# Dense projections of a gated hybrid decoder layer: row block by row block over all column tiles

## Chip, cores and metric

The kernel runs on all 8 cores of one Trainium2 chip. Each core takes one of the 8 prompts (2048 positions) and 16 of the 128 samples (8 positions each); no core waits for another. The metric is device microseconds of the slowest core.

## What is computed

One decoder layer on channels-first activations, for the prompt and for the samples with the same weights:

```
h = RMSNorm(x)*(1+scale1)+shift1 ;  z = h @ w_in      # 1024 -> 6656 channels
A: conf_v*sigmoid(conf_g) -> causal conv, width 31 -> LayerNorm -> swish -> w_conf_out
B: conv, width 4 -> block-diagonal gates r, i -> linear scan over positions
   -> * gelu(rnn_gate) -> w_rnn_out                   # 1280 -> 1024
x += gate1 * ((sigmoid(mgA)*A + sigmoid(mgB)*B) @ w_out)
h = RMSNorm(x)*(1+scale2)+shift2 ; u = h @ w_up       # 1024 -> 6144
x += gate2 * ((gelu(conv3(u_gate)) * conv3(u_value)) @ w_down) ; final RMSNorm
```

The modulation (shift, scale, gate) is silu(c) @ w_ada + b_ada. New convolution and scan states are outputs too.

## The kernel before

Channels lie on the 128 partitions, positions along the free dimension. The 2048 prompt positions are done in two passes of 1024, each as two column tiles of 512; pass 0 has a third tile of 128 columns, the samples (`pass_tiles`). So pass 0 has tiles of 512, 512 and 128 columns and pass 1 has two of 512.

A projection has one slab of weights for each 128 output channels: `kc` blocks of 128x128, one for each 128 input channels (a row block). GpSimd loads slabs into a ring of 8 buffers `WB` (L1123), in the order in which TensorE uses them, and a buffer comes free when the last matmul of its slab has ended. Every matmul has its own weight load. A slab's outputs, one PSUM bank for each column tile, are made tile by tile: all 8 matmuls of tile 0 into one bank, then all of tile 1, then those of the sample tile. That is `proj` (matmul L369), and written out by itself for the gates (L503), for w_rnn_out (L555, two half slabs of 5 blocks into the same banks) and for w_up (L581).

`bank(freed, event)` gives out the 8 PSUM banks in turn and waits for whoever had to read the bank's last contents. Who that is stands in `freed`: ScalarE copies or applies a function (`rx_a` L668, `gelu_a` L672, `sigm_a` L696, `gate_a` L711, `mga_a` L766, `up_a` L783), VectorE multiplies (`u_v` L930 and L926, `ya_v` L1000 and L1008, `x_v` L863). Two banks are held out of the turn while the LayerNorm sums are open (from t0 to t7 below), so that the ring has six then.

A GLU pair, called v and g here (token v, `vg`), matters most. Its value slab v is made first and its gate slab g next; ScalarE turns g into a tanh (GT, L696), and only then does VectorE multiply it with v (US, L930; L926 for the samples) and so free the banks of v. In pass 0 eight tiny matmuls for the modulation follow in a bank of their own (`adaln`, L379).

The work of the mixing stage is a string written out by hand (`mix_plan`), which all engines walk. Tokens: r rnn input and gate (slabs rx and hg), k conv of width 4, v GLU pair, u its VectorE part, G gates (slabs rg and ig), S root, X scan, m and a the merge gates, c and t conv of width 31 and its LayerNorm sums, l LayerNorm, o w_rnn_out, C w_conf_out. TensorE's part of it is

```
r0 m0 r2 r3 G0 r4 v0 G1 v1 r5 v2 r6 G2 G3 r7 c0 v3 r8 r9 G4 v4 m1 G5 m2 c1 t0 m3 v5 t1
G6 c2 G7 t2 c3 m4 v6 t3 m5 c4 G8 v7 t4 m6 G9 c5 c6 t5 m7 c7 t6 t7 a0 a1 a2 ...
```

The w_out projection and the last group of w_down go through `sweep` (L420), which takes tile 0 of all slabs first. The feed-forward part (`pairs_plan`) alternates w_up slabs (L581), the width-3 conv by diagonal matmuls (L600) and w_down (L369). `rms_ch` (L394) sums squares.

Of the kernel before, what the change touches and what calls it, by code (L numbers as in the profile page):

```python
# [26 lines left out]
GF = 4  # L27
# [120 lines left out]
def build(nc, dram, counts, dry):  # L148
# [42 lines left out]
    RX = alloc("RX", [128, 10, 3 + TP + NS * 11], BF16)  # L191
# [14 lines left out]
    PSB = [nc.alloc_psum_tensor("psb%d" % i, [128, 512], F32).ap() for i in range(8)]  # L206
# [32 lines left out]
    with contextlib.ExitStack() as stk:  # L239
# [96 lines left out]
        def pe_program(e):  # L336
# [24 lines left out]
            def proj(name, key, ref, kc, rhs, ready, tiles, freed):  # L361
                wt, m = slab(ref, kc)
                for ct in tiles:
                    ev = (name,) + key + (ct.idx,)
                    b = bank(freed, *ev)
                    counts.bank[ev] = b
                    for k in range(kc):
                        ready(k, ct)
                        ins = e.matmul(PSB[b][:, 0:ct.cn], lhsT=wt[:, k, :], rhs=rhs(k, ct), start=(k == 0), stop=(k == kc - 1))  # L369
                    ins.then_inc(*mm.up(*ev))  # L370
                mm.also("slab", m)

            def adaln(fc):
# [69 lines left out]
            for p in range(NPASS):  # L443
# [31 lines left out]
                for what, i in mix_plan():  # L475
                    if what == "rx" and i == 0:
                        got = [slab(("w_in", o + j), 8) for j in (0, 1) for o in (16, 26)]
                        for ct in tiles:
                            for j in (0, 1):
                                rx_tile("rx", j, *got[2 * j], ct, rx_a)  # L480
                                rx_tile("hg", j, *got[2 * j + 1], ct, gelu_a)
                            if p > 0 and ct.idx == 0:
                                for old in pass_tiles(p - 1)[1:]:
                                    rms("nf", p - 1, old)
                    elif what == "rx" and i >= 2:
                        proj("rx", (p, i), ("w_in", 16 + i), 8, hr, h1_ready, tiles, rx_a)
                        proj("hg", (p, i), ("w_in", 26 + i), 8, hr, h1_ready, tiles, gelu_a)
                    elif what == "vg":
                        proj("v", (p, i), ("w_in", i), 8, hr, h1_ready, tiles, u_v)
                        proj("g", (p, i), ("w_in", 8 + i), 8, hr, h1_ready, tiles, sigm_a)  # L490
                        if p == 0:
                            adaln(16 + i)
                    elif what == "gates":
                        for name in ("rg", "ig"):
                            wt, m = slab(("w_" + name, i), 3)
                            kl = KLIST[i]
                            for ct in tiles:
                                ev = (name, p, i, ct.idx)
                                b = bank(gate_a, *ev)
                                counts.bank[ev] = b  # L500
                                for t, k in enumerate(kl):
                                    w.wait_ge(*conv4_v.at(p, k, ct.idx))
                                    ins = e.matmul(PSB[b][:, 0:ct.cn], lhsT=wt[:, t, :], rhs=ct.halo_r(RX, k, 3, 0), start=(t == 0), stop=(t == len(kl) - 1))  # L503
                                ins.then_inc(*mm.up(*ev))
                            mm.also("slab", m)
                    elif what == "cv":
                        b = bank(conv_a, p, i)
                        counts.bank[("conv", p, i)] = b
                        w.wait_ge(*cw_v.at(p, i))
                        w.wait_ge(*halo_p.at("u", p))  # L510
                        w.wait_ge(*u_in[i // 4].at(p))
                        for a in range(NT):
                            ins = e.matmul(PSB[b][:, 0:NPH], lhsT=CW[:, i % NCW, 4 * a:4 * a + 4, :], rhs=UP[:, i, a:a + NPH], start=(a == 0), stop=(a == NT - 1))  # L513
                        if p == 0:
                            w.wait_ge(*halo_p.at("old"))
                            w.wait_ge(*s_in[i // 4].at())
                            for a in range(NT):
                                o = NB + NPH + NS * a
                                ins = e.matmul(PSB[b][:, NPH:ncol], lhsT=CW[:, i % NCW, 4 * a:4 * a + 4, :], rhs=UP[:, i, o:o + 2 * NS], start=(a == 0), stop=(a == NT - 1))
                        ins.then_inc(*mm.up("conv", p, i))  # L520
                    elif what == "st":
                        if i == 0:
                            bs = bank(mean_a, p)
                            bq = bank(var_v, "var", p)
                            held.update((bs, bq))
                            counts.bank[("sum", p)] = bs
                            counts.bank[("sumsq", p)] = bq
                            w.wait_ge(*idn_in.at())
                        for g in (2 * i, 2 * i + 1):
                            w.wait_ge(*conv_a.at(p, g))  # L530
                            ins = e.matmul(PSB[bs][:, 0:ncol], lhsT=OB, rhs=UP[:, g, 0:ncol], start=(g == 0), stop=(g == 31))
                            if g == 31:
                                ins.then_inc(*mm.up("sum", p))
                            w.wait_ge(*sq_a.at("c", p, i))
                            ins = e.matmul(PSB[bq][:, 0:ncol], lhsT=OB, rhs=SQC[:, i % 2, g % 2, 0:ncol], start=(g == 0), stop=(g == 31))
                        ins.then_inc(*sqmm.up("c", p, i))
                        if i == 15:
                            held.difference_update((bs, bq))
                    elif what == "mgb":
                        proj("mgb", (p, i), ("w_in", 44 + i), 8, hr, h1_ready, tiles, mgb_a)  # L540
                        if p == 0:
                            adaln(24 + i)
                    elif what == "ro":
                        bo = {}
                        for ct in tiles:
                            ev = ("ro", p, i, ct.idx)
                            bo[ct.idx] = bank(ya_v, *ev)
                            counts.bank[ev] = bo[ct.idx]
                        for half in range(2):
                            wt, m = slab(("w_ro", i, half), 5)  # L550
                            for ct in tiles:
                                for k in range(5):
                                    j = 5 * half + k
                                    w.wait_ge(*hg_v.at(p, j))
                                    ins = e.matmul(PSB[bo[ct.idx]][:, 0:ct.cn], lhsT=wt[:, k, :], rhs=ct.flat2(HG, j), start=(j == 0), stop=(j == 9))  # L555
                                ins.then_inc(*mm.up("ro" if half else "ro0", p, i, ct.idx))
                            mm.also("slab", m)
                        if p == 0:
                            adaln(32 + i)
                    elif what == "mga":  # L560
                        proj("mga", (p, i), ("w_in", 36 + i), 8, hr, h1_ready, tiles, mga_a)
                        if p == 0:
                            adaln(40 + i)
                    elif what == "co":
                        proj("co", (p, i), ("w_co", i), 8, vr, v_ready, tiles, ya_v)

                sweep("wo", (p,), [("w_out", f) for f in range(8)], 8, lambda k, ct: ct.flat2(YA, k), ya_ready, tiles, x_v, "n2", p)
                for what, q, i in pairs_plan():
                    if what == "proj":
                        got = {}  # L570
                        for half, k2, ct in up_chunks(q, i, tiles):
                            c = 24 * half + q * GF + k2
                            if c not in got:
                                got[c] = slab(("w_up", c), 8)
                            wt, m = got[c]
                            ev = ("up", p, c, ct.idx)
                            b = bank(up_a, *ev)
                            counts.bank[ev] = b
                            for k in range(8):
                                h2_ready(k, ct)  # L580
                                ins = e.matmul(PSB[b][:, 0:ct.cn], lhsT=wt[:, k, :], rhs=hr(k, ct), start=(k == 0), stop=(k == 7))  # L581
                            ins.then_inc(*mm.up(*ev))
                            mm.also("slab", m)
# [935 lines left out]
```

## Times and profile before

| | |
|---|---|
| median of 3 runs | 1600.26 us (1599.69 to 1792.55) |
| profiled execution | 1588.91 us |
| its span, slowest core (6) | 1587.3 us; the other cores 1571.2 to 1582.7 |
| TensorE busy | 1448.0 us (91%) |
| VectorE, ScalarE, GpSimd busy | 938.3, 664.2, 338.1 us |
| mean granted TensorE clock | 0.970 (all cores 0.970 to 0.974) |

Times in rows are microseconds from the start of the span; "mean" is nanoseconds of one instruction. Rows of a timeline merge neighbouring instructions of one kind: start, how long until the last has ended, engine, line, what is written from what, the number, and in brackets the idle time before and what ended it. Ends of matmuls are modelled, with some 0.16 us of draining at the end.

### The profile page before, as it was taken

How to read it: one execution, taken by the hardware profiler on the slowest of the kernel's cores; microseconds unless marked ns; L12 is line 12 of the kernel's file. 1: busy time of each engine (PE TensorE's matmuls, PEld its weight loads, DVE VectorE, ACT ScalarE, POOL GpSimd, SP SyncE). 2: the span in 40 equal slices, each digit the busy share in tenths (PEclk: the TensorE clock that was granted, in tenths of full speed). 3: DMA queues.
4: the chain of work that ended last, by engine and by line, in shares of the span. 5: the costliest groups of instructions: out<-in, count | busy, mean ns of one | idle time of the engine just before them, and what ended most of it. 6: DMA issues, size and time to landing. Idle time of an engine off the chain costs nothing.

```text
span 1587.3 us, 27214 instructions; the slowest of 8 cores (1571.2 to 1587.3 us)
## 1 busy us (share of the span) xinstructions
PE 1448.0 (91%) x8476; PEld 727.8 (46%) x8476; DVE 938.3 (59%) x1467; ACT 664.2 (42%) x1158; POOL 338.1 (21%) x835
## 2 busy tenths in 40 slices
PE   2567999999998999999998799998999899999994
PEld 1233556665544455555543344455544344444441
DVE  2449788877657353353345698888766634443345
ACT  3324667667004423322335456675710433223323
POOL 3024222113201222122220132213111121222120
PEclk9988999999998999999999799999999999999997
DMA  9573646449984243343351485434486424443342
GB/s 187 107 90 63 99 65 99 72 76 177 163 212 74 44 68 41 54 71 43 49 110 21 105 166 94 76 61 68 73 151 130 68 38 63 70 72 48 52 71 109
DMA packets 114408, 138.82 MB, mean 87 GB/s; under 512 B 24016, under 2 KB 65136, under 8 KB 114272
## 3 DMA queue, kind: packets, MB, share of 16 engines
q0 software_dynamic: 74064, 101.43, 43.5%
q1 hardware_dynamic: 40208, 35.67, 7.9%
q8 instruction: 75, 1.23, 0.3%
q14 instruction: 61, 0.50, 0.1%
HBM read 213.96 MB, written 12.32 MB: 143 GB/s over the span
## 4 chain that ended last, share of the span: by engine, by line
PE 80%; DVE 6%; DMA 6%; issue 4%; ACT 2%; POOL 1%; DVEq 0%; SPq 0%; ACTq 0%; POOLq 0%
PE psb L369 32%; PE psb L581 21%; PE psb L600 8%; PE psb L420 4%; PE psb L555 4%; PE psb L513 4%; PE psb L503 3%; DVE GT L823 2%; DMA X<-xT 2%; DMA WB<-w_co 2%; DMA WB<-w_ada 1%; PE psb L394 1%; DVE STAT L906 1%; DMA WPH<-w_ph 1%; ACT SQ L626 1%
## 5 line engine op out<-in xcount | busy, mean ns | idle before, releaser
L581 PE MATMUL psb<-H,WB 128*128 128x512 bf16 (+1 forms) x1920 | 367.2, 350 | 6.2 <-DVE H L832 4.5
L369 PE MATMUL psb<-H,WB 128*128 128x512 bf16 (+1 forms) x1920 | 360.8, 347 | 0.4 <-DVE US L930 0.4
L581 PEld LDWEIGHTS psb<-H,WB 128*128 128x128 bf16 x1920 | 173.9, 98 | 193.1 <-issue 15.7
L369 PEld LDWEIGHTS psb<-H,WB 128*128 128x128 bf16 x1920 | 172.8, 98 | 180.8 <-issue 1.6
L1057 DVE SCALAR_TENSOR_TENSOR GV<-psb,PV,FT 128x512 bf16<-128x512 f32 (+1 forms) x120 | 78.0, 669 | 286.1 <-ACT FT L795 270.5
L783 ACT ACTIVATE UPB<-psb 128x512 bf16<-128x512 f32 (+1 forms) x240 | 123.2, 532 | 254.1 <-PE psb L581 230.7
L863 DVE SCALAR_TENSOR_TENSOR X<-psb,MOD,X 128x512 f32<-128x512 f32 x224 | 164.6, 749 | 109.8 <-PE psb L369 65.1
L795 ACT ACTIVATE FT<-psb,PV 128x512 f32<-128x512 f32 (+1 forms) x120 | 74.3, 623 | 186.8 <-PE psb L600 182.0
L369 PE MATMUL psb<-GV,WB 128*128 128x512 bf16 (+1 forms) x800 | 148.7, 347 | 0.0
L600 PE MATMUL psb<-UPB,DG 128*128 128x512 bf16 (+1 forms) x720 | 141.3, 348 | 1.3 <-POOL UPB L1227 1.3
L1123 POOL DMA_DIRECT2D WB<-w_in x104 | 55.9, 538 | 296.0 <-PE psb L369 102.9
L626 ACT ACTIVATE SQ<-X 128x512 bf16<-128x512 f32 (+1 forms) x104 | 52.8, 548 | 136.2 <-DVE X L863 63.8
L1123 POOL DMA_DIRECT2D WB<-w_dn x96 | 50.6, 528 | 267.6 <-PE psb L581 237.9
L369 PEld LDWEIGHTS psb<-GV,WB 128*128 128x128 bf16 x800 | 71.7, 98 | 75.5
L600 PEld LDWEIGHTS psb<-UPB,DG 128*128 128x128 bf16 x720 | 65.4, 97 | 70.8 <-issue 2.6
L394 PE MATMUL psb<-SQ,ONES 128*128 128x512 bf16 (+1 forms) x120 | 45.5, 413 | 56.4 <-ACT SQ L626 53.9
L1123 POOL DMA_DIRECT2D WB<-w_up x96 | 50.7, 528 | 192.2 <-PE psb L369 85.0
L936 DVE TENSOR_TENSOR CW<-IDN,WPH 128x1152 bf16<-128x1152 bf16 x64 | 82.6, 1354 | 5.6 <-PE psb L513 3.9
L503 PE MATMUL psb<-RX,WB 128*128 128x512 bf16 (+1 forms) x260 | 55.0, 362 | 24.5 <-DVE RX L910 12.5
L555 PE MATMUL psb<-HG,WB 128*128 128x512 bf16 (+1 forms) x400 | 75.6, 347 | 0.5 <-ACT X L766 0.5
L513 PE MATMUL psb<-UP,CW 128*128 128x256 bf16 x576 | 71.3, 276 | 5.2 <-ACT UP L723 5.1
L906 DVE SCALAR_TENSOR_TENSOR STAT<-RX,PV,STAT 128x512 f32<-128x512 bf16 (+1 forms) x100 | 67.1, 671 | 10.6
(137 smaller groups left out, 1713.5 us busy)
## 6 DMA issues: line engine op xcount, KB each, us to landing
WB<-w_in POOLq DMA_DIRECT2D x104, 256.0 KB, 4.8
WB<-w_up POOLq DMA_DIRECT2D x96, 256.0 KB, 4.7
X<-xT SPq DMA_DIRECT2D x48, 256.0 KB, 11.3
WB<-w_ada POOLq DMA_DIRECT2D x48, 256.0 KB, 7.0
WB<-w_dn POOLq DMA_DIRECT2D x96, 128.0 KB, 2.9
yT<-X SPq DMA_DIRECT2D x32, 256.0 KB, 2.3
WB<-w_ro POOLq DMA_DIRECT2D x32, 160.0 KB, 4.7
UP<-US SPq DMA_DIRECT2D x64, 64.0 KB, 3.7
```

What stands on the lines that cost most here:

```text
L369: ins = e.matmul(PSB[b][:, 0:ct.cn], lhsT=wt[:, k, :], rhs=rhs(k, ct), start=(k == 0), stop=(k == kc - 1))
L503: ins = e.matmul(PSB[b][:, 0:ct.cn], lhsT=wt[:, t, :], rhs=ct.halo_r(RX, k, 3, 0), start=(t == 0), stop=(t == len(kl) - 1))
L513: ins = e.matmul(PSB[b][:, 0:NPH], lhsT=CW[:, i % NCW, 4 * a:4 * a + 4, :], rhs=UP[:, i, a:a + NPH], start=(a == 0), stop=(a == NT - 1))
L555: ins = e.matmul(PSB[bo[ct.idx]][:, 0:ct.cn], lhsT=wt[:, k, :], rhs=ct.flat2(HG, j), start=(j == 0), stop=(j == 9))
L581: ins = e.matmul(PSB[b][:, 0:ct.cn], lhsT=wt[:, k, :], rhs=hr(k, ct), start=(k == 0), stop=(k == 7))
L600: ins = e.matmul(PSB[b][:, 0:ct.cn], lhsT=DG3[:, dk, 3 * half + tap, :], rhs=ct.halo_r(UPB, sl, 2, tap), start=(tap == 0), stop=(tap == 2))
L783: e.activation(out=ct.halo_w(UPB, ub + GF * half + k2, 2), in_=ps(ct, "up", p, c, ct.idx), func=AF.Copy).then_inc(*up_a.up("up", p, c, ct. ...
L863: e.scalar_tensor_tensor(out=xv, in0=ps(ct, *event), scalar=modp(ct, sec, f), in1=xv, op0=ALU.mult, op1=ALU.add).then_inc(*x_v.up(*event))
L906: e.scalar_tensor_tensor(out=ct.tmp(tb), in0=ct.halo_r(RX, i, 3, tap), scalar=pv("wrc", i * 4 + tap), in1=ct.tmp(tb), op0=ALU.mult, op1=AL ...
L936: e.tensor_tensor(out=CW[:, i % NCW, :, :], in0=MASK.unsqueeze(1).to_broadcast([128, NT * 4, 32]), in1=WPH[:, i, :].unsqueeze(2).to_broadc ...
L1057: e.scalar_tensor_tensor(out=ct.flat(GV, gb + i), in0=ps(ct, "cv", p, q, i, ct.idx), scalar=pv("bfd", 24 + q * GF + i), in1=ct.tmp(fa), op ...
L1123: e.dma_start(out=WB[:, m % NWB, 0:kc * 128], in_=src).then_inc(*slab_in[m % NWB].up(m))
```

## The change

In `proj`, in the gates, in w_rnn_out and in w_up (all slabs but the first pairs (0,0) and (0,1), which keep tile order) the two inner loops change places. A slab first takes the banks of all its tiles. Then the row blocks go one after the other, each over all tiles in turn, so that three banks (two in pass 1) are open at a time. The number of matmuls and of weight loads is the same. Each tile's "done" is signalled in the last row block. `sweep`, `rx_tile` (r0) and the convs keep their order.

```diff
@@ proj
                 for ct in tiles:
                     ev = (name,) + key + (ct.idx,)
-                    b = bank(freed, *ev)
-                    counts.bank[ev] = b
-                    for k in range(kc):
+                    counts.bank[ev] = bank(freed, *ev)
+                for k in range(kc):
+                    for ct in tiles:
+                        ev = (name,) + key + (ct.idx,)
                         ready(k, ct)
-                        ins = e.matmul(PSB[b][:, 0:ct.cn], lhsT=wt[:, k, :], rhs=rhs(k, ct), start=(k == 0), stop=(k == kc - 1))
-                    ins.then_inc(*mm.up(*ev))
+                        ins = e.matmul(PSB[counts.bank[ev]][:, 0:ct.cn], lhsT=wt[:, k, :], rhs=rhs(k, ct), start=(k == 0), stop=(k == kc - 1))
+                        if k == kc - 1:
+                            ins.then_inc(*mm.up(*ev))
@@ gates: the same exchange, with w.wait_ge(*conv4_v.at(p, k, ct.idx)) ahead of each matmul
@@ ro
-                            for ct in tiles:
-                                for k in range(5):
-                                    j = 5 * half + k
-                                    w.wait_ge(*hg_v.at(p, j))
+                            for k in range(5):
+                                j = 5 * half + k
+                                w.wait_ge(*hg_v.at(p, j))
+                                for ct in tiles:
                                     ins = e.matmul(PSB[bo[ct.idx]][:, 0:ct.cn], lhsT=wt[:, k, :], rhs=ct.flat2(HG, j), start=(j == 0), stop=(j == 9))
-                                ins.then_inc(*mm.up("ro" if half else "ro0", p, i, ct.idx))
+                                    if k == 4:
+                                        ins.then_inc(*mm.up("ro" if half else "ro0", p, i, ct.idx))
@@ w_up
-                        for half, k2, ct in up_chunks(q, i, tiles):
+                        if (q, i) != (0, 0):
+                            for half in (0, 1) if (q, i) != (0, 1) else ():
+                                c = 24 * half + q * GF + i
+                                proj("up", (p, c), ("w_up", c), 8, hr, h2_ready, tiles, up_a)
+                        for half, k2, ct in up_chunks(q, i, tiles) if (q, i) == (0, 0) else ():
```

## Rows read from the trace of the kernel before

**Rows 1.** Windows: us; PE, PEld, DVE, ACT, POOL busy (x); clock; DMA share; GB/s.
```profile
161.00:372.00 211.00, 208.78 (x1771) 126.67 (x1768) 169.02 (x246) 143.46 (x254) 50.87 (x91) 1.00 0.58 84
525.00:820.00 295.00, 295.00 (x1814) 152.18 (x1813) 127.65 (x261) 91.69 (x183) 64.53 (x245) 1.00 0.41 62
1260.00:1545.00 285.00, 285.00 (x1317) 128.65 (x1316) 113.96 (x169) 86.48 (x138) 60.49 (x184) 1.00 0.41 59
```
**Rows 2.** Chain that ended last: two w_up slabs, pass 0 and pass 1.
```profile
527.16 7.80 PE psb L581 x48
...
1267.45 6.91 PE psb L581 x32
```
**Rows 3.** Timeline of TensorE: LayerNorm sums, two banks in turn.
```profile
252.16 0.28 PE L531 MATMUL psb<-UP,IDN 128*128 128x288 bf16 x1
252.28 0.28 PE L535 MATMUL psb<-SQC,IDN 128*128 128x288 bf16 x1
```
**Rows 4.** Timelines of TensorE, ScalarE, VectorE: pair v5 (pass 0), then G6.
```profile
257.24 7.96 PE L369 MATMUL psb<-H,WB 128*128 128x512 bf16 x48
...
266.76 3.13 PE L503 MATMUL psb<-RX,WB 128*128 128x512 bf16 x18 [0.37 <-DVE US L930]
...
263.12 0.60 ACT L696 ACTIVATE GT<-psb 128x512 f32<-128x512 f32 x1 [5.01 <-PE psb L369]
...
263.83 1.07 DVE L930 SCALAR_TENSOR_TENSOR US<-GT,psb 128x512 bf16<-128x512 f32 x1 [2.91 <-ACT GT L696]
265.55 1.07 DVE L930 SCALAR_TENSOR_TENSOR US<-GT,psb 128x512 bf16<-128x512 f32 x1 [0.65 <-ACT GT L696]
266.52 0.44 DVE L926 SCALAR_TENSOR_TENSOR US<-GT,psb 128x64 bf16<-128x64 f32 x2
```
**Rows 5.** Timelines of ScalarE and VectorE: pair v6, where the tiles come in a burst.
```profile
293.36 1.28 ACT L696 ACT_TABLE_LOAD   x1 [1.80 <-PE psb L369]
294.65 1.25 ACT L696 ACTIVATE GT<-psb 128x512 f32<-128x512 f32 x3
...
295.36 2.03 DVE L930 SCALAR_TENSOR_TENSOR US<-GT,psb 128x512 bf16<-128x512 f32 x2 [2.46 <-ACT GT L696]
```
**Rows 6.** Timelines of VectorE and TensorE: pair v2 (pass 0), then r6.
```profile
177.43 1.07 DVE L930 SCALAR_TENSOR_TENSOR US<-GT,psb 128x512 bf16<-128x512 f32 x1 [0.66 <-ACT GT L696]
...
177.13 7.96 PE L369 MATMUL psb<-H,WB 128*128 128x512 bf16 x48
```
**Rows 7.** Timeline: VectorE on pair v0, and gates G1 behind it on TensorE.
```profile
148.35 2.01 DVE L930 SCALAR_TENSOR_TENSOR US<-GT,psb 128x512 bf16<-128x512 f32 x2
...
149.54 3.94 PE L503 MATMUL psb<-RX,WB 128*128 128x512 bf16 x15 [11.63 <-DVE US L930]
```
**Rows 8.** Timelines: ScalarE on gates G3, TensorE on r7.
```profile
192.72 2.92 ACT L711 ACTIVATE X<-psb,HB 128x512 f32<-128x512 f32 x6
...
190.88 7.96 PE L369 MATMUL psb<-H,WB 128*128 128x512 bf16 x48
```
**Rows 9.** Timelines of TensorE on a1 and of ScalarE on a0.
```profile
349.99 4.06 PE L369 MATMUL psb<-H,WB 128*128 128x512 bf16 x24
...
351.97 1.26 ACT L766 ACTIVATE X<-psb 128x512 f32<-128x512 f32 x3 [4.02 <-PE psb L369]
```
**Rows 10.** Timelines, pass 1: VectorE on pair v0, TensorE from v1 on.
```profile
946.45 2.08 DVE L930 SCALAR_TENSOR_TENSOR US<-GT,psb 128x512 bf16<-128x512 f32 x2
...
947.79 27.79 PE L369 MATMUL psb<-H,WB 128*128 128x512 bf16 x128
```
**Rows 11.** Timeline of VectorE: last w_conf_out slab of pass 0, tile 0.
```profile
458.89 1.05 DVE L1017 TENSOR_TENSOR YA<-YA,GT 128x512 bf16<-128x512 bf16 x1
```
**Rows 12.** Waits of TensorE, modulation after v6: us in total, times, longest.
```profile
PE psb L379 <- DVE US L930: 1.1, 1, 1.1
```
**Rows 13.** Timeline of TensorE: w_conf_out slabs after a wait of 4.90 us.
```profile
440.43 10.76 PE L369 MATMUL psb<-V,WB 128*128 128x512 bf16 x48 [4.90 <-DMA WB<-w_co]
```
**Rows 14.** Groups by line and form: the 128-column tile in proj; busy, mean ns.
```profile
L369 PE MATMUL psb<-H,WB 128*128 128x128 bf16 x384 | 29.3, 219 | 0.0
```

More of the change, by code:

```diff
@@ L498, in pe_program @@
                                 ev = (name, p, i, ct.idx)
-                                b = bank(gate_a, *ev)
-                                counts.bank[ev] = b
-                                for t, k in enumerate(kl):
+                                counts.bank[ev] = bank(gate_a, *ev)
+                            for t, k in enumerate(kl):
+                                for ct in tiles:
+                                    ev = (name, p, i, ct.idx)
                                     w.wait_ge(*conv4_v.at(p, k, ct.idx))
-                                    ins = e.matmul(PSB[b][:, 0:ct.cn], lhsT=wt[:, t, :], rhs=ct.halo_r(RX, k, 3, 0), start=(t == 0), stop=(t == len(kl) - 1))
-                                ins.then_inc(*mm.up(*ev))
+                                    ins = e.matmul(PSB[counts.bank[ev]][:, 0:ct.cn], lhsT=wt[:, t, :], rhs=ct.halo_r(RX, k, 3, 0), start=(t == 0), stop=(t == len(kl) - 1))
+                                    if t == len(kl) - 1:
+                                        ins.then_inc(*mm.up(*ev))
                             mm.also("slab", m)
@@ L550, in pe_program @@
                             wt, m = slab(("w_ro", i, half), 5)
-                            for ct in tiles:
-                                for k in range(5):
-                                    j = 5 * half + k
-                                    w.wait_ge(*hg_v.at(p, j))
+                            for k in range(5):
+                                j = 5 * half + k
+                                w.wait_ge(*hg_v.at(p, j))
+                                for ct in tiles:
                                     ins = e.matmul(PSB[bo[ct.idx]][:, 0:ct.cn], lhsT=wt[:, k, :], rhs=ct.flat2(HG, j), start=(j == 0), stop=(j == 9))
-                                ins.then_inc(*mm.up("ro" if half else "ro0", p, i, ct.idx))
+                                    if k == 4:
+                                        ins.then_inc(*mm.up("ro" if half else "ro0", p, i, ct.idx))
                             mm.also("slab", m)
```

## Prediction

> **What bounds the kernel now.** I read the windows by stage first, then TensorE's waits, then the chain that ended last, then the timelines of TensorE, ScalarE and VectorE around each place where a bank changes hands. In the feed-forward parts TensorE is busy for the whole of both windows, 295 and 285 us, at clock 1.00, while VectorE and ScalarE are busy for less than half [rows 1]. From v1 to c7 in pass 0 (161 to 372 us) it idles for 2.2 of 211 us, but there VectorE has 169 us of work and ScalarE 143 [rows 1]. So the kernel is bound by TensorE's stream, and the change can gain only inside the stream or lose where it puts new waits into it.
>
> **Part 1: the stream itself.** Two w_up slabs are 32 matmuls of 512 columns in pass 1, 6.91 us, so 215.9 ns each; in pass 0, 16 of 128 columns come on top and it is 7.80 us, so 0.89 us or 56 ns for each small one [rows 2]. At 2.4 GHz 512 and 128 columns take 213.3 and 53.3 ns. Between them lies some 2.5 ns for each matmul, and the weight load is hidden already, even behind a 128-column tile. Weight loads are not taken out; at best one whose block is already in the array costs less. The change covers about 5,460 matmuls (3,040 of L369, 1,760 of L581, 400 of L555, 260 of L503); two of three in pass 0 and one of two in pass 1 repeat the block before them, some 3,280. Bounds: a gain of 3,280 x 2.5 ns = 8 us, or nothing. The nearest row is that of the LayerNorm sums: they change bank with every matmul over one block of weights and start 0.12 us apart, where 288 columns are 0.120 us [rows 3]. Changing banks costs nothing, and a repeated load gives at most a nanosecond or two. I take 0.
>
> The Trainium skill (TensorE: Matmul & The Clock Gate, A second HAM failure mode: psum-queue depth-cycling) says that cycling through banks in each iteration makes the array idle for moments between groups, often enough that the clock swings. The sums of rows 3 lie in a window with clock 1.00, so the trace speaks against it here; by the rule the time would be that of rival D.
>
> **Part 2: bank waits after a GLU pair in pass 0.** This is the main term. Count banks from the start of v: v takes three, g three, the modulation one, and the next slab needs three more. With 8 banks these are one old bank and those of v's tiles 0 and 1. Before, the second and third were wanted 1.7 and 3.45 us into the slab; now all are wanted at its start. They come free later too: g's tile 0 used to be done 0.45 + 1.73 us before the pair's end E, its tile 1 0.45 us before; now both end in the last row, 0.27 and 0.06 us before E.
> Work it out on v5, where E = 257.24 + 7.80 = 265.04. g's tile 0 left the array at 262.86 and ScalarE began at 263.12, 0.26 later; VectorE began 0.71 after that [rows 4]. From E: ScalarE begins at -0.02 now, VectorE at +0.69. Two such VectorE instructions on end take 2.03 us [rows 5], so tile 1 is freed at +2.72, and the sample tile some 0.35 later. A freed bank reaches TensorE 0.15 later (266.76 against 265.55 + 1.07, rows 4): +2.87 and +3.2.
> (a) v1 to v4 are followed by r5, r6, r8 and m1, with 8 banks. TensorE started the next slab at E + 0.20: after v2 at 177.13, while v's tile 1 came free only at 178.50 [rows 6]. Now it starts at E + 2.87. Four times 2.67 = 10.7 us.
> (b) v5 to v7, with 6 banks. The modulation takes v's tile 0, and the slab after it needs the sample tile's bank. v5: the start moves from E + 1.72 [rows 4] to E + 3.2, 1.5 us; v7 is alike, 1.5. In v6 ScalarE's table load of 1.28 us starts only when g's tile 0 is done [rows 5]: everything is 1.15 us later, 2.0. Sum 5.0.
> (c) G1 behind v0: VectorE is late by itself. TensorE did 3 matmuls of G1 ahead and 15 from 149.54 on. Now all 18 start at 148.35 + 2.01 + 0.15 = 150.5 [rows 7], and need 12 x 0.216 + 6 x 0.056 = 2.9 us at full clock, twice that at half: between 0.1 and 2.9 later, I take 1.2.
> Nothing behind these hides them, as TensorE had no slack in this stage.
>
> **Part 3: banks that wait for ScalarE.** r7 needs the bank of G3's first tile as its third. ScalarE had read it at 192.72 + 0.6, 2.4 us after the slab's start at 190.88 [rows 8]; with 0.15 for the release and some 0.5 by which the gates' tiles come later, 3.1 us. The same at a1, whose third bank is a0's first: free at 351.97 + 0.6 against a start at 349.99 [rows 9], 2.7 less what v7 and m7 have shifted already; with m7 and a2 2.9. v7 behind G8 0.7, crumbs 0.3. Sum 7.0. VectorE and ScalarE gain on TensorE with every stall, so this could also be 3.
> Pass 1 has two tiles and takes 4 of 8 banks for a pair. Only v1 behind v0 (VectorE done at 948.53, slab start 947.79: 0.9 us) [rows 10] and G6 behind v5 (six banks, some 1.1) are left: 2 us.
> Ends of stages: the last w_conf_out slab's tile 0 leaves the array 1.9 us later than before. Its sum was ready at 458.89 + 1.05 = 459.94 [rows 11], now at 461.84, and w_out, whose sweep begins at 460.0, wants it with its eighth matmul at 461.5: 0.5 with the release, in each pass, and 0.8 where squares queue behind the burst of w_up copies. Sum 1.8.
> Feed-forward: up slabs are read by ScalarE within 1.3 us and needed 5 us later; w_down slabs start 1.95 us apart in pass 0 and VectorE takes about as long, with a whole slab of room in 8 banks. 0.
>
> **Part 4: the clock.** Waits of up to 1.1 us in this stage left it at 1.00 [rows 1, 12]. After the wait of 4.90 us 48 matmuls took 10.76 instead of 7.80 us [rows 13, 2]. There are five new waits of 2.7 to 3.1 us: between 0 and 5 x 3.0. They are nearer to the short ones; I take 0.9 each, 4.5.
>
> **Sum.** 10.7 + 5.0 + 1.2 + 7.0 + 2.0 + 1.8 + 4.5 = 32.2 us. From the profiled execution (1588.9) that makes 1621; the median of the runs is 11.4 us above it, and 1600.3 + 32 = 1632.
>
> **Rivals.**
> A, half the stalls (1606 to 1621): VectorE and ScalarE catch up during each stall, part 3 falls to 3, the clock stays up. For it: every stall gives them some 3 us. Against: in part 2 they wait for TensorE's last row, not the other way round, so that their lead is worth nothing there.
> B, the clock goes at every wait (1644 to 1665): 5 x 3.0 in place of 4.5, and once more at the waits of 1.5 to 2 us, some 20 us over the sum without the clock of 27.7, or more. For it: the halved clock after 4.90 us. Against: the waits of up to 1.1 us did not do it.
> C, not slower (1594 to 1602): the load ahead of or behind the 128-column tile is what is exposed, and the new order puts it under a 512-column matmul. For it: the small form's busy time is 29.3 / 384 = 76 ns, 23 above its stream [rows 14]; over some 1,090 such matmuls that is 25 us, which with 8 for repeated blocks outweighs the stalls. It decides as soon as more than 25 ns of each small matmul are load. Against: the chain gives 56 ns, not 76 [rows 2]; the rest is busy time at the seams.
> The Trainium skill (TensorE: Matmul & The Clock Gate, Back-to-back issue gap) puts a pair of load and 128-column matmul at about 81 ns in a sustained stream, which would be C; rows 2 disagree with it.
> D, bank cycling breaks the clock (about 1690 and more): if two in five slabs of the 580 us of feed-forward ran at the pace of rows 13 (10.76 for 7.80, 38% longer), it would be 580 x 0.4 x 0.38 = 88 us. For it: no bank has been changed with every 512-column matmul so far. Against: rows 3.
>
> **Chances.** Forecast (1622 to 1643) 0.59, A 0.17, B 0.19, C 0.03, D 0.02. A measurement of this kernel tells about 2% from no change, so slower begins at 1632.3, in the middle of the forecast: I give 0.28 of it to slower and 0.31 to within 2%. Slower 0.28 + 0.19 + 0.02 = 0.49, same 0.31 + 0.17 + 0.02 = 0.50, faster 0.01. The range 1612 to 1652 leaves out the outer halves of A and B, and C and D.
>
> **What would show it.** In the new trace's waits TensorE on US should rise from some 13 us (11.63 and 1.1) [rows 7, 12] to some 30, in pass 0 above all, 2.7 us each after v1 to v4; about 3 us on ScalarE's gates at r7 and 2 at the merge gates. Two w_up slabs should still take 7.80 and 6.91 us and the feed-forward windows the same time; were they shorter, the stream gained and part 1 is wrong. A clock below 1.00 between 161 and 372 us shows part 4. It is wrong as a whole if TensorE's waits in pass 0's mixing grow by less than 10 us.

## The result, and the profile after

The changed kernel takes 1641.0 us in the median (1634.47 to 1641.72, 4 runs) against 1599.97 us for the kernel before on the same chip: ratio 1.0259 [1.0218, 1.0299], so it is slower, by 41 us. On another chip the same two kernels took 1638.42 and 1593.72 us, 45 apart (g1 below). Its profiled execution took 1641.4 us, with a span of 1639.6 us on core 3, 52.3 more than the span shown before. The lines moved a little: proj is L370 now, the gates L506, the modulation L381, US L939 and L935, the gates' ScalarE part L720, the merge gates L742 and L775, GT L705. New names in the rows are L517, the convolution of width 31 (ScalarE reads it out at L732, UP), and L992, where VectorE reads the LayerNorm sums (STAT).

Chain that ended last, after: two w_up slabs of pass 0; in pass 1 two w_up slabs (32 matmuls) and 64 matmuls of w_down behind them.
```profile
585.75 7.80 PE psb L370 x48
...
1348.00 20.72 PE psb L370 x96
```
The stream is what it was [rows 2]: 7.80 us, and 20.72 / 3 = 6.91 us for each 32 matmuls of 512 columns. Taking the small tile under the large ones or repeating a block of weights gave nothing.

Windows, after: the mixing stage of pass 0 in two halves, then both feed-forward parts. Columns as in rows 1.
```profile
161.00:276.00 115.00, 102.03 (x659) 53.66 (x658) 74.21 (x122) 62.01 (x105) 24.43 (x44) 0.93 0.50 74
276.00:400.00 124.00, 111.42 (x1055) 72.46 (x1053) 87.48 (x117) 74.21 (x135) 22.55 (x42) 1.00 0.45 70
573.00:868.00 295.00, 295.00 (x1815) 152.27 (x1813) 126.77 (x262) 85.52 (x183) 64.23 (x244) 1.00 0.41 62
1312.00:1593.00 281.00, 281.00 (x1303) 127.15 (x1302) 110.92 (x171) 78.56 (x135) 60.13 (x182) 1.00 0.42 60
```
In the mixing stage TensorE now idles 13.0 and 12.6 us where it idled 2.2 in all [rows 1], and in the first half the clock is 0.93. Feed-forward has no wait at all, and as many matmuls in its 295 us (1815) as before (1814).

Waits of TensorE, after: for what, us in total, times, longest.
```profile
PE psb L506 <- DVE US L939: 13.3, 2, 12.4
...
PE psb L370 <- DMA WB<-w_co: 10.8, 1, 10.8
PE psb L370 <- DVE US L939: 10.4, 5, 2.5
PE psb L381 <- DVE US L939: 6.5, 3, 3.0
PE psb L517 <- ACT UP L732: 5.9, 1, 5.9
...
PE psb L370 <- ACT X L720: 3.0, 1, 3.0
...
PE psb L370 <- DVE STAT L992: 2.1, 1, 2.1
PE psb L370 <- ACT YA L742: 2.0, 2, 1.7
PE psb L370 <- ACT X L775: 2.0, 2, 1.6
```
On US it waits 13.3 + 10.4 + 6.5 = 30.2 us, before 12.0 + 1.1 + 0.4 = 13.5 (11.63 of it at G1 [rows 7]). One by one:

Timeline of TensorE, after, from G1 to a3 of pass 0.
```profile
154.97 4.95 PE L506 MATMUL psb<-RX,WB 128*128 128x512 bf16 x18 [12.41 <-DVE US L939]
...
170.42 15.76 PE L370 MATMUL psb<-H,WB 128*128 128x512 bf16 x96 [2.51 <-DVE US L939]
...
188.87 9.64 PE L370 MATMUL psb<-H,WB 128*128 128x512 bf16 x48 [2.50 <-DVE US L939]
...
207.46 10.83 PE L370 MATMUL psb<-H,WB 128*128 128x512 bf16 x48 [2.96 <-ACT X L720]
...
233.65 17.44 PE L370 MATMUL psb<-H,WB 128*128 128x512 bf16 x96 [2.51 <-DVE US L939]
...
263.58 5.74 PE L370 MATMUL psb<-H,WB 128*128 128x512 bf16 x24 [2.50 <-DVE US L939]
...
287.21 7.96 PE L370 MATMUL psb<-H,WB 128*128 128x512 bf16 x48 [1.66 <-ACT YA L742]
296.91 0.35 PE L381 MATMUL psb<-CTb,WB 128*128 128x17 bf16 x8 [1.74 <-DVE US L939]
...
330.77 0.35 PE L381 MATMUL psb<-CTb,WB 128*128 128x17 bf16 x8 [3.01 <-DVE US L939]
...
354.02 0.35 PE L381 MATMUL psb<-CTb,WB 128*128 128x17 bf16 x8 [1.73 <-DVE US L939]
...
389.53 4.06 PE L370 MATMUL psb<-H,WB 128*128 128x512 bf16 x24 [1.59 <-ACT X L775]
...
401.46 4.06 PE L370 MATMUL psb<-H,WB 128*128 128x512 bf16 x24 [2.06 <-DVE STAT L992]
```
The brackets at 170.42, 188.87, 233.65 and 263.58 are the waits after v1 to v4, four times 2.5 us. At full clock 48 of these matmuls take 7.96 us, 96 take 15.76 and 24 take 4.06. After four of the five waits in the first half the slab was longer: 1.68 + 2.87 + 1.68 + 1.68 = 7.9 us on this core, the slowest. On the other seven the same slabs lost 1.7 to 4.9 us. In the second half waits of up to 3.01 us left the clock at 1.00.

Timelines of VectorE and of ScalarE on pair v2, after.
```profile
186.70 2.02 DVE L939 SCALAR_TENSOR_TENSOR US<-GT,psb 128x512 bf16<-128x512 f32 x2 [6.66 <-ACT GT L705]
```
```profile
186.01 1.25 ACT L705 ACTIVATE GT<-psb 128x512 f32<-128x512 f32 x3 [5.27 <-PE psb L370]
```
g's two large tiles are ready together now, so VectorE does both on end and frees v's second bank at 188.72; TensorE starts 0.15 later, at 188.87. Before, tile 0 had gone ahead of tile 1 [rows 4, 6].

### The profile page after: what moved, and what is told of

Read it like the earlier page. It is cut to its first block, busy times and chain, and to the rows that moved or that the text cites. A ratio compares the mean times of both kernels' runs of the same rounds, so it can differ in the third digit from the quotient of the medians.

```text
span 1639.6 us, 27220 instructions; the slowest of 8 cores (1620.4 to 1639.6 us)
## 1 busy us (share of the span) xinstructions
PE 1463.0 (89%) x8476; PEld 732.1 (45%) x8476; DVE 931.2 (57%) x1467; ACT 646.1 (39%) x1158; POOL 344.3 (21%) x835
## 4 chain that ended last, share of the span: by engine, by line
PE 75%; DVE 9%; DMA 6%; issue 5%; ACT 2%; SPq 1%; POOL 0%; DVEq 0%; ACTq 0%; POOLq 0%
PE psb L370 49%; PE psb L609 8%; PE psb L559 4%; PE psb L422 4%; PE psb L517 3%; DMA X<-xT 3%; PE psb L506 3%; DVE GT L832 2%; DMA WB<-w_co 2%; DVE STAT L915 2%; PE psb L396 1%; DVE CW L945 1%; DMA WPH<-w_ph 1%; ACT SQ L635 1%; DVE US L939 1%
## 5 line engine op out<-in xcount | busy, mean ns | idle before, releaser
L370 PE MATMUL psb<-H,WB 128*128 128x512 bf16 (+1 forms) x3680 | 700.7, 350 | 20.9 <-DVE US L939 10.4
L370 PEld LDWEIGHTS psb<-H,WB 128*128 128x128 bf16 x3680 | 331.6, 99 | 371.0 <-issue 35.6
L872 DVE SCALAR_TENSOR_TENSOR X<-psb,MOD,X 128x512 f32<-128x512 f32 x224 | 160.4, 747 | 118.0 <-PE psb L370 83.8
L792 ACT ACTIVATE UPB<-psb 128x512 bf16<-128x512 f32 (+1 forms) x240 | 113.7, 532 | 285.8 <-PE psb L370 257.0
L370 PE MATMUL psb<-GV,WB 128*128 128x512 bf16 (+1 forms) x800 | 148.7, 347 | 0.0
L370 PEld LDWEIGHTS psb<-GV,WB 128*128 128x128 bf16 x800 | 71.6, 98 | 75.5
L506 PE MATMUL psb<-RX,WB 128*128 128x512 bf16 (+1 forms) x260 | 56.0, 363 | 24.9 <-DVE US L939 13.3
L517 PE MATMUL psb<-UP,CW 128*128 128x256 bf16 x576 | 71.6, 276 | 6.0 <-ACT UP L732 5.9
L370 PE MATMUL psb<-V,WB 128*128 128x512 bf16 x320 | 62.5, 357 | 10.8 <-DMA WB<-w_co 10.8
L720 ACT ACTIVATE X<-psb,HB 128x512 f32<-128x512 f32 (+1 forms) x100 | 54.7, 629 | 33.6 <-PE psb L506 33.3
```

The lines of the kernel that those rows point to most:

```text
L370: ins = e.matmul(PSB[counts.bank[ev]][:, 0:ct.cn], lhsT=wt[:, k, :], rhs=rhs(k, ct), start=(k == 0), stop=(k == kc - 1))
L506: ins = e.matmul(PSB[counts.bank[ev]][:, 0:ct.cn], lhsT=wt[:, t, :], rhs=ct.halo_r(RX, k, 3, 0), start=(t == 0), stop=(t == len(kl) - 1))
L792: e.activation(out=ct.halo_w(UPB, ub + GF * half + k2, 2), in_=ps(ct, "up", p, c, ct.idx), func=AF.Copy).then_inc(*up_a.up("up", p, c, ct. ...
L872: e.scalar_tensor_tensor(out=xv, in0=ps(ct, *event), scalar=modp(ct, sec, f), in1=xv, op0=ALU.mult, op1=ALU.add).then_inc(*x_v.up(*event))
```

## The experiments

Ratios are to the kernel before on the same chip, with their 95% interval. e1 to e4 shared one chip, e6, f1, f2 and f3 a second, e5, g1, g2 and f4 a third; only on the third did the unaltered changed kernel run beside its variants.

**Feed-forward alone in row order, mixing in tile order (e1_ffn_rows).**
```diff
-    proj("v", (p, i), ("w_in", i), 8, hr, h1_ready, tiles, u_v)
+    proj_tiles("v", (p, i), ("w_in", i), 8, hr, h1_ready, tiles, u_v)
...
```
(`proj_tiles` is the old loop; all slabs of the mixing stage call it, gates and w_rnn_out are as before, w_up and w_down go by rows.)


> Row order in w_up and w_down only; the mixing stage keeps tile order. Bank-wait theory: no new waits anywhere, two w_up slabs still take 7.80 and 6.91 us, 1600 us, ratio 0.998 to 1.002. Rival (the stream gains where a block is repeated or a small tile's load is hidden): some 2560 matmuls, 1500 of them repeats at up to 2.5 ns, and up to 20 ns for each of 510 small ones: ratio 0.990 to 0.997. Rival (changing banks at every matmul disturbs the array or its clock): ratio above 1.01, clock below 1.00 in the feed-forward part.


Measured: 1.0008 [0.9988, 1.0028]. Rivals C (a gain in the stream) and D (clock lost by changing banks) are both out: the whole loss sits in the mixing stage. The Trainium skill (TensorE: Matmul & The Clock Gate, A second HAM failure mode: psum-queue depth-cycling) tells of a matmul kernel whose clock swings because it cycles through banks in each iteration; with a new bank at every 512-column matmul, the windows' 1.00 and this ratio disagree with it.

**Tile order, but all banks of a slab taken first (e2_banks_first).**
```diff
                 for ct in tiles:
                     ev = (name,) + key + (ct.idx,)
-                    b = bank(freed, *ev)
-                    counts.bank[ev] = b
+                    counts.bank[ev] = bank(freed, *ev)
+                for ct in tiles:
                     for k in range(kc):
```


> Tile order, but all banks of a slab are taken before its first matmul. My theory has two parts: all banks at once, and tiles that end late. With the first part alone TensorE should wait about 1.5 us after each of v1 to v4 (tile 1 of v free at E + 1.57 + 0.15 instead of wanted at E + 0.20), 2.7 us at r7, little after v5 to v7, with less of the clock lost: ratio 1.007 to 1.014. If the late ends alone cost the time (rival), 0.998 to 1.003; if the taking of banks alone does, 1.022 to 1.030.


Measured: 1.0119 [1.0091, 1.0147]. Timeline of TensorE, e2_banks_first, after v1 and at r7, and after v1 on core 0:
```profile
166.81 15.54 PE L370 MATMUL psb<-H,WB 128*128 128x512 bf16 x94 [1.58 <-DVE US L934]
...
200.31 9.54 PE L370 MATMUL psb<-H,WB 128*128 128x512 bf16 x47 [2.50 <-ACT X L719]
```
```profile
165.36 15.76 PE L370 MATMUL psb<-H,WB 128*128 128x512 bf16 x96 [1.36 <-DVE US L938]
```
In the first row the record of the slab's first matmul (0.22 us) is missing, so the wait is 1.36 us, as on core 0. Wanting the banks at the start of the slab makes 1.4 us of each wait of 2.5; the other 1.1 comes from tiles that end late.

**Row order, gate slab ahead of value slab (e3_rows_gate_first), and the same in the kernel before (e4_tiles_gate_first).** GT is then ready before v's tiles are, and VectorE needs only v itself.
```diff
-    proj("v", (p, i), ("w_in", i), 8, hr, h1_ready, tiles, u_v)
     proj("g", (p, i), ("w_in", 8 + i), 8, hr, h1_ready, tiles, sigm_a)
+    proj("v", (p, i), ("w_in", i), 8, hr, h1_ready, tiles, u_v)
```


> The changed kernel with the gate slab g ahead of the value slab v in each GLU pair, so that the next slab's second and third banks are those of g, which ScalarE frees while v is still being made. Theory: the 2.5 us waits after v1 to v4 and the 1.9 to 3.0 us ones after v5 to v7 go, and with them four drops of the clock: 18 to 25 us less, ratio 1.010 to 1.015 to the kernel before. Rival (row order costs by itself, whoever holds the banks): 1.022 or more.

> The kernel before with g ahead of v. In tile order the pairs cost little but the waits of 11.6 us at G1 and 1.1 and 0.4 us elsewhere: G1's first slab no longer needs v0's banks, so 1 to 3 us can go. Theory: ratio 0.996 to 1.000. If g first helped as much here as in row order (rival: it is not about banks that are wanted at once), 0.985 to 0.990.


Measured: 1.011 [1.0089, 1.013] and 0.9953 [0.9935, 0.9971], the second a little better than expected. All waits on US after v1 to v7 are gone; r7 is left in the first half, with G1 (11.4 us) ahead of it. Timeline of TensorE, e3_rows_gate_first:
```profile
193.71 9.64 PE L370 MATMUL psb<-H,WB 128*128 128x512 bf16 x48 [2.95 <-ACT X L720]
```
In tile order G1 falls from 11.63 us [rows 7] (10.7 to 11.6 on the eight cores) to 9.1 to 10.3, and the small waits of 1.1 and twice 0.4 on US go.

**Row order except in the GLU pairs (e5_pair_tiles), beside the changed kernel unaltered (g1_rows_again).** The two slabs of the last diff call the old loop.


> The changed kernel with tile order in the GLU pairs' slabs v and g alone. The pair's tiles then end as early as in the kernel before, but the slab behind it still takes all its banks at once. Theory: waits of 1.5 us in place of 2.5 after v1 to v4, none or under 1 us after v5 and v7, the 3.0 us at r7 as before: 0.006 to 0.012 below the ratio of the changed kernel, near 1.017. Rival (only the banks at once count): within 0.003 of the changed kernel.

> The changed kernel once more, unaltered, on one chip with the three beside it, since runs of different calls can't be compared to a few thousandths. Theory: 1.022 to 1.030.


Measured: 1.0118 [1.0077, 1.016] beside 1.0283 [1.0242, 1.0324]; 0.0165 is 26 us and more than expected. Waits of TensorE, g1_rows_again, then e5_pair_tiles:
```profile
PE psb L506 <- DVE US L939: 13.4, 2, 12.5
...
PE psb L370 <- DVE US L935: 8.3, 3, 2.9
PE psb L381 <- DVE US L939: 6.5, 3, 3.0
PE psb L517 <- ACT UP L732: 5.9, 1, 5.9
...
PE psb L370 <- DVE US L939: 2.9, 2, 2.5
```
```profile
PE psb L518 <- DVE US L951: 12.7, 1, 12.7
...
PE psb L382 <- DVE US L947: 7.1, 5, 1.6
...
PE psb L393 <- DVE US L951: 1.1, 1, 1.1
...
PE psb L518 <- DVE US L947: 0.8, 1, 0.8
```
US falls from 31.1 to 21.7 us; that was expected. Not expected: the wait for UP, 5.9 us in pass 1, is gone too. In the profiled executions, with pairs by tiles, it is there on 1 of 8 cores of the kernel before, none of e1, e4 and e5 and 1 of e2, 2 of 40 in all. With pairs by rows it is there on 5 of the changed kernel, 7 of g1, 7 of e3, 2 of e6, 4 of g2 and 2 of f2, 27 of 48. The row order of the pairs makes it frequent; it doesn't make it certain, and by what step is not shown.

**Where the wait for UP comes from.** TensorE waits for ScalarE's UP, and ScalarE for a copy of 32 columns on GpSimd (`keep_u`, L1174; L1165 before). Timelines of GpSimd and VectorE on core 3 of the changed kernel, then of GpSimd on core 0 of the kernel before and on core 4 of the changed kernel:
```profile
1146.08 10.45 POOL L1174 TENSOR_SCALAR ST<-UP 128x32 f32<-128x32 bf16 x1
```
```profile
1142.34 14.03 DVE L945 TENSOR_TENSOR CW<-IDN,WPH 128x1152 bf16<-128x1152 bf16 x11
```
```profile
1089.23 2.08 POOL L1165 TENSOR_SCALAR ST<-UP 128x32 f32<-128x32 bf16 x2
```
```profile
1137.52 1.59 POOL L1174 TENSOR_SCALAR ST<-UP 128x32 f32<-128x32 bf16 x2
```
The copy on core 3 ends at 1156.53, when VectorE's eleven multiplications on end do (1156.37). The Trainium skill (SBUF — State Buffer, Who interferes with whom) says that a VectorE instruction with two inputs in SBUF contends with a GpSimd instruction that reads SBUF, and that the one issued later blocks until the first finishes. The trace agrees that the copy is held, but for some eight such instructions, not one. On the other two cores VectorE works through the same string without a pause (12 multiplications in 15.34 us, from 1084.72 and from 1133.79), and two copies are through in 2.08 and 1.59 us. So the string can hold a copy and need not; what decides is not shown.

**That copy moved to ScalarE (f1_rows_keep_act); the 1.6 MB copy of the old convolution states, which GpSimd's queue issued ahead of the w_co slabs, moved to SyncE in the feed-forward part (f2_rows_cso_late).**
```diff
+ (ScalarE, "cv") e.activation(out=kept, in_=tail, func=AF.Identity, scale=0.5 if last else 1.0).then_inc(*uh_a.up(p, ch))
- (GpSimd)        e.tensor_copy(out=UH[:, 4 * ch:4 * ch + 4, :], in_=tail).then_inc(*halo_p.up("uh", p, ch))
...
- (GpSimd) e.dma_start(out=dram["cso"], in_=dram["cs_in"][:, :, 2 * NS:8 * NS]).then_inc(*cso_out.up())
+ (SyncE)  w.wait_ge(*mm.at("up", p, 4, tiles[-1].idx))
+ (SyncE)  e.dma_start(out=dram["cso"], in_=dram["cs_in"][:, :, 2 * NS:8 * NS]).then_inc(*cso_out.up())
```


> The changed kernel, with the small copy of each conv chunk's tail taken from GpSimd to ScalarE, which has to wait for it. In pass 1 GpSimd's copy takes 10 us on most cores while VectorE builds conv weights; TensorE waits 5.9 us for it at a conv and loses clock. Theory: that wait goes on all cores, t0 to C0 of pass 1 takes 132 us on each instead of 133 to 141; the slowest core gains 5 to 9 us: ratio 1.017 to 1.023. Rival (the slowest core is set elsewhere, or the wait moves to ScalarE): 1.024 or more.

> The changed kernel, with the 1.6 MB copy of the old conv state (memory to memory) issued by SyncE in the feed-forward part of pass 0, not by GpSimd ahead of the w_conf_out slabs. Theory: the wait of 10 to 12 us for w_co (4.9 in the kernel before's profile, 0 to 10 on its cores) is due to this copy being ahead in the queue, and goes: 6 to 12 us less, ratio 1.017 to 1.022. Rival (the weights are late because activations are reloaded at the same time): the wait stays above 5 us, ratio 1.024 or more.


Measured: 1.0257 [1.023, 1.0284], a miss, and 1.0217 [1.0186, 1.0248], as expected. Each took its own wait away on all 8 cores (with the copy on ScalarE other waits for UP grew by about 1 us). What each is worth in time is not settled: the unaltered kernel did not run beside them, and both intervals overlap those of its 1.0259 and 1.0283. The spans of the cores show why one edit alone does little. Cores of the changed kernel, and core 7's timeline of TensorE at w_co:
```profile
core 0: 1638.3 us, clock 0.964
...
core 3: 1639.6 us, clock 0.961
...
core 5: 1628.0 us, clock 0.967
core 6: 1637.6 us, clock 0.963
core 7: 1620.4 us, clock 0.969
```
```profile
476.99 9.55 PE L370 MATMUL psb<-V,WB 128*128 128x512 bf16 x48 [5.16 <-DVE YA L1026]
```
Cores 0, 3 and 6 have both waits long (5.9 us for UP; 11.2, 10.8 and 11.8 for w_co) and end at 1637.6 to 1639.6 us. Core 1 has UP alone, core 2 UP and 2.6 us at the w_co slabs, cores 4, 5 and 7 4.8, 9.5 and 5.2 us there and no UP; these end at 1620.4 to 1628.0 us, 10 to 19 us earlier. On cores 2 and 7 the profile puts the wait down to VectorE, but it goes with the state copy: from the first w_conf_out slab of pass 0 to w_out all 24 cores of f2, f3 and f4 take 41.3 to 41.6 us, those of the changed kernel 41.4 to 55.4. The metric is the slowest core. In f1 the cores that wait 8.4 to 10.4 us for w_co end at 1627.9 to 1633.3 us, two that wait 5.5 and 4.4 us there at 1624.7 and 1624.6, and two that wait for neither at 1612.2 and 1612.6: one loss removed, the other still sets the end.

**Needless matmuls in the five long waits of the first half (e6_rows_fill, and again as g2_rows_fill_again beside g1).** 52 in all, into the bank that the slab's own first matmul overwrites.
```diff
                     counts.bank[ev] = bank(freed, *ev)
+                    for _ in range(fill if ct.idx == 0 else 0):
+                        ready(0, ct)
+                        e.matmul(PSB[counts.bank[ev]][:, 0:ct.cn], lhsT=wt[:, 0, :], rhs=rhs(0, ct), start=True, stop=True)
```


> The changed kernel with matmuls that nothing needs (10 at r5, r6, r8 and m1, 12 at r7, 512 columns each, 216 ns) put into the five long bank waits of pass 0, into the slab's first bank, which the slab then overwrites. They fit into waits of 2.5 and 3.0 us. Theory: the waits stay but the array is not idle, so the clock does not drop: the slabs behind them take 7.80 instead of 9.5 to 10.8 us, 7 to 10 us less than the changed kernel, ratio 1.015 to 1.021. Rival (slow slabs have another cause, such as reading three banks in turn): 52 matmuls of 0.216 us more or less add nothing or up to 11 us, ratio 1.025 or above.

> The changed kernel with needless matmuls in the five long bank waits of pass 0, once more, beside the changed kernel. Its first profile had the slabs behind the waits at 7.80 us again, but its time did not show it. Theory (the halved clock behind those waits is 5 to 8 us of the loss): 0.003 to 0.006 below the ratio of the run beside it. Rival (the clock drops elsewhere instead, for instance by chance at waits that stay): within 0.002 of it.


Measured: 1.0242 [1.0199, 1.0286] and 1.0249 [1.0198, 1.03], beside g1's 1.0283; the first misses its 1.015 to 1.021, the second is 0.0034 below g1 as expected. Timeline of TensorE, e6_rows_fill, after v2 and at r7:
```profile
188.63 7.96 PE L373 MATMUL psb<-H,WB 128*128 128x512 bf16 x48 [0.39 <-DVE US L942]
...
205.55 7.96 PE L373 MATMUL psb<-H,WB 128*128 128x512 bf16 x48 [0.36 <-ACT X L723]
```
The slabs keep the full clock (7.96 in place of 9.64 and 10.83), and so do all five slabs on all 16 cores of the two runs. From the first gates of pass 0 to the first w_conf_out slab g2's cores take 334.9 to 338.2 us and g1's, beside it, 339.6 to 343.1. In the median it is not certain: the intervals overlap. In e6 the two slowest cores (1629.5 and 1629.4 us) are the only two with the waits for UP and w_co; the other six end at 1609.3 to 1620.4. So the cost of the halved clock, some 5 us a core, is seen in the traces, not in the median.

**All three changes in tile order (f3_tiles_all) and in row order (f4_rows_all)**: gate slab first, the small copy on ScalarE, the state copy late.


> The kernel before (tile order) with g ahead of v, the tail copy on ScalarE and the state copy late. The last two waits are there in tile order too, on some cores. Theory: 7 us from g first, 5 to 9 from w_co, 0 to 5 from the tail copy on the cores that have it: ratio 0.987 to 0.993. Rival (other waits take their place): 0.995, no more than g first alone.

> Row order with g ahead of v, the tail copy on ScalarE and the state copy late: what f3 has in tile order. Theory: r7, the merge gates and the LayerNorm bank still make TensorE wait for some 9 us and cost clock; 6 to 10 us above the kernel with the three edits in tile order, ratio 1.000 to 1.006. Rival (once the waits behind the pairs are gone row order is free): 0.990 to 0.994.


Measured: 0.9908 [0.9883, 0.9933] and 1.002 [1.0001, 1.0039]. f3 beats both kernels. On none of the 16 cores does TensorE wait for w_co or, with a convolution, for UP. Between the two lie 17 us (1596.13 and 1578.72; the kernel before took 1593.72 and 1592.96 on their chips), where 6 to 10 were expected. The profiles put it between the first gates of pass 0 and its first w_conf_out slab: 317.4 to 319.1 us in f4 against 300.2 to 301.9 in f3. The banks that ScalarE and VectorE hold at r7 and behind explain 7.1 us of it as waits, G1 (11.0 to 11.9 us in place of 9.1 to 10.2) some 2; the rest was not taken apart. Waits of TensorE, f4_rows_all:
```profile
PE psb L371 <- ACT X L721: 3.0, 1, 3.0
PE psb L371 <- DVE STAT L999: 2.1, 1, 2.1
PE psb L371 <- ACT YA L749: 2.0, 2, 1.7
```

## Why the prediction was right, and where it was short

It said 1632 us in 1612 to 1652, undecided between within 2% and slower; the median is 1641.0. The sum was 32 and the difference 41 us (45 in g1), so the main mechanism was right and the sum short. That the number lies well inside the range owes something to the base: 1600.3 us, where the kernel before took 1593.0 to 1593.7 on the three other chips.

- **Part 1, the stream (0): right.** Same slabs to 0.01 us, e1 at 1.0008.
- **Part 2, waits after pairs (16.9): right.** After v1 to v4 2.51, 2.50, 2.51 and 2.50 us of idle time for a start 2.67 us later that also covers 0.16 us of draining. v5 to v7: 1.74 + 3.01 + 1.73 less the 0.37, 1.11 and 0.37 of before = 4.6 (5.0 forecast). G1: 12.41 against 11.63 us, and all 18 matmuls behind it in 4.95; the stretch from the end of v0 to v1 grew by 1.1. e3 shows the cause, as its turned pairs have none of these waits, and e2 and e3 together the two halves of it.
- **Part 3, banks held by ScalarE (7.0): nearly right where it looked, two missed.** r7 2.96; m7, a1 and a2 0.81 + 1.59 + 0.38 = 2.8 for 2.9; v7 behind G8 nothing for 0.7. Not seen: v5 behind m3 (1.66 us on YA, where ScalarE loads a table first) and a3 on the bank of the LayerNorm sum (2.06 on STAT; the last sums, t7, stand behind a2 in the kernel and not, as the order ahead of the prediction has it, before a0). I counted banks through ScalarE's copies and VectorE's US only and called the rest crumbs of 0.3; a slab that wants three banks at once meets every late reader. Some 3 us short. The ends of stages (1.8) cost about 1.0: w_out waits 0.30 and 0.36 us on its sum.
- **Part 4, the clock (4.5): mis-sized on the core that counts.** The slabs behind the waits lost 7.9 us on the slowest core, 1.7 to 4.9 on the others. The price of one halved slab had been read too near to the short waits: waits of 2.5 us did cost it, though not each. Of the 40 slabs behind the five waits 21 were slowed: after v2 on all eight cores, after v1, at r7, after v3 and after v4 on 2, 3, 3 and 5. Rival B, every wait at 3 us and the shorter ones too, went too far: behind 1.7 to 3.0 us in the second half nothing was lost.
- **Pass 1 (2.0): the larger loss was overlooked.** The waits looked for were 0.34 (v1) and 0.88 (G6). The larger loss is GpSimd's copy held behind VectorE, with 5.9 us of waiting and a slow stretch behind it. Timeline of TensorE, after, the convolutions of pass 1:
```profile
1126.17 4.11 PE L517 MATMUL psb<-UP,CW 128*128 128x256 bf16 x36
...
1157.62 4.00 PE L517 MATMUL psb<-UP,CW 128*128 128x256 bf16 x18 [5.86 <-ACT UP L732]
```
Half as many matmuls take the same time there. From the first convolution of width 31 in pass 1 (at 1038 us) to the first w_conf_out slab the cores of the changed kernel take 179.1 us without this wait and 186.8 to 187.1 with it; before it was 177.8, and 184.6 on the one core that had it. So it costs a core some 8 us, and it is on the slowest core of the changed kernel, of g1 and of e3. The core profiled before had it too (5.1 us), so it adds little to the 52 us between the two spans. The prediction names this wait nowhere and did not ask on how many cores it falls.
- **w_co.** 10.8 against 4.9 us [rows 13] makes 5.9 of the 52 us between the two profiled spans. It isn't the change's: e1, whose mixing stage is that of before, waits 4.8 to 12.2 us there, by core.

The profiled spans differ by 52 us and the medians by 41, since the execution shown before was a quick one (1588.91 of 1600.26). Of the 52, 4.1 lie ahead of the first projection (61.61 and 65.71 us) and are not the change's either; by the first w_up slabs of pass 0 it is 47.9 (502.52 and 550.41), and all that follows adds 4.4.

## What to carry to other kernels

Before opening k PSUM banks at once, list for each slab who read the last contents of all k, and when; each bank is wanted at the slab's start and given back at its end, so the consumer's whole burst comes onto TensorE's path. Where one slab's result waits for another's (a gate), make the gating slab first: it was a gain in either order here (e3, e4). And look at every core before calling a wait part of the kernel: the slowest core is the one on which the rare waits meet.

## What the runs showed of the hardware

- A repeated block of weights gives TensorE nothing: 16 matmuls of 128 columns still add 7.80 - 6.91 = 0.89 us, in either order, and changing the bank with each matmul cost nothing (e1: 1.0008, clock 1.00).
- Equal waits of 2.5 us were not followed by equal clocks: after v2 the next 48 matmuls took 9.64 in place of 7.96 us on every core of the changed kernel whose records are complete, after v1 the next 96 kept their 15.76 on six of eight. Some ten needless matmuls in the wait kept the full pace on all 16 cores.
- GpSimd's copy of 32 columns takes 0.30 us alone, as at 1104.79 on core 6 of the kernel before, and 10.45 us beside a string of VectorE multiplications; beside the same string on other cores two took 1.59 and 2.08 us.
- A copy of 1.6 MB from memory to memory ahead of the weights in GpSimd's queue holds w_co back by up to 12 us; moved away, the wait is gone on all 24 cores looked at.
